# Moving each retention head's gate projection under the head's own chain

## What was changed

The gate's products leave `rproj_gen(h)` and become `rgate_gen(h)`, with the token block as the outer loop. The fill under chain h is now the gate of head h, then head h+1 without its gate. Ahead of chain 0 stand six products fewer. Under chain 7 the fill is the six gate products of head 7 and then eight products of the merge stage.

```diff
@@ rproj_gen
             P.kz[h, c6] = u
             P.add("kz", h, c6, u)
             yield 0.4
+
+    def rgate_gen(h):
         ld = P.load("w_in", win_idx(7168 + 256 * h))
-        for e in range(2):
-            for nb in range(3):
+        for nb in range(3):
+            for e in range(2):
                 u = P.pool(RB, 0, 1)
                 P.sg[h, e, nb] = u
                 P.add("rg", h, e, nb, ld, u)
...
     def rproj_time(h):
-        return 12 * 3.46 + 0.8 + (20.9 if h >= 2 else 0.0)
+        return 6 * 3.46 + 0.8 + (20.9 if h >= 2 else 0.0)
...
     for h in range(7):
-        weave(chain_gen(h), CHAIN_W, rproj_gen(h + 1), rproj_time(h + 1))
+        weave(chain_gen(h), CHAIN_W, itertools.chain(rgate_gen(h), rproj_gen(h + 1)), 6 * 3.46 + rproj_time(h + 1))
...
-    weave(itertools.islice(c7, 5), 5.8, firstc(2), 2 * 3.46)
+    g7 = rgate_gen(7)
+    weave(itertools.islice(c7, 5), 5.8, itertools.islice(g7, 2), 2 * 3.46)
     assert not held_last
     P.add("load_oa", 0, P.oq[6, 2])
-    weave(c7, CHAIN_W - 5.8, firstc(12), 12 * 3.46)
+    weave(c7, CHAIN_W - 5.8, itertools.chain(g7, firstc(8)), 12 * 3.46)
```

## What the kernel has to compute

```python
z = h @ w_in
q_a, k_a, v_a, q_r, k_r, v_r, g_r, gate_a, gate_r = jnp.split(z, IN_OFFSETS, axis=-1)
...
    scores = jnp.einsum('bhcid,bhcjd->bhcij', qc, kc) * dmat[None, :, None]
    inner = jnp.einsum('bhcij,bhcje->bhcie', scores, vc)
    u = jnp.einsum('bhcjd,bhcje->cbhde', kc * zeta[None, :, None, :, None], vc)
    ...
    s_fin, s_prev = lax.scan(step, s0, u)      # s = g_chunk * s + u_c
    cross = jnp.einsum('bhcid,cbhde->bhcie', qc, s_prev) * xi[None, :, None, :, None]
    return (inner + cross).reshape(b, h, L, dv), s_fin
...
o_r = ((o_r - mu) * lax.rsqrt(var + EPS)).transpose(0, 2, 1, 3).reshape(b, L, RET_V)
o_r = (o_r * ret_norm.astype(jnp.float32)).astype(h.dtype) * jax.nn.silu(g_r)
merged = jax.nn.sigmoid(gate_a) * (o_a @ w_ba) + jax.nn.sigmoid(gate_r) * (o_r @ w_br)
return merged @ w_out, k_a, v_a, s_f.astype(h.dtype), s_b.astype(h.dtype)
```

## Baseline

| | before |
|---|---|
| time, median of 3 runs | 3690.43 us |
| profiled execution, its own time | 3696.74 us |
| its span (slowest core; the cores' range) | 3695.7 us (3673.9 to 3695.7) |
| TensorE busy (matmul) | 3368.8 us, 91% |
| VectorE busy | 1087.8 us, 29% |
| ScalarE busy | 720.8 us, 20% |
| 1000 to 1100 us (retention): TensorE, VectorE, ScalarE busy | 98.24, 62.22, 26.93 us |
| 1380 to 1420 us (last chain): TensorE busy, granted clock | 27.23 us of 40, 0.83 |

### One profiled run, no edit

The page is one execution under the profiler, slowest core; times in us unless marked ns, Lnnn a source line. Parts: engine busy times, 40 slices in busy tenths (PEclk is TensorE's granted clock), DMA queues, the critical chain, the costliest instruction groups (busy, mean ns, idle before and its releaser), DMA issues.

```text
span 3695.7 us, 51986 instructions; the slowest of 8 cores (3673.9 to 3695.7 us)
## 1 busy us (share of the span) xinstructions
PE 3368.8 (91%) x19697; PEld 1719.1 (47%) x19697; DVE 1087.8 (29%) x2685; ACT 720.8 (20%) x1454; POOL 221.8 (6%) x417
## 2 busy tenths in 40 slices
PE   2587888898999998979997998999999999999998
PEld 2243555664566554434443443444444444444443
DVE  1354444324666664112122113111012010210104
ACT  3232555552222220001111111100000000100001
POOL 0000000000000000000000000000000000000000
PEclk9898999999999999989998999999999999999999
DMA  9966445332332247989999997999889998899986
GB/s 201 166 120 114 94 77 99 74 75 44 66 69 61 49 82 155 187 160 189 193 177 203 177 177 158 195 171 168 146 151 211 171 168 150 152 216 170 169 146 132
DMA packets 99922, 525.29 MB, mean 142 GB/s; under 512 B 11808, under 2 KB 35296, under 8 KB 41056
## 3 DMA queue, kind: packets, MB, share of 16 engines
q0 software_dynamic: 61392, 422.60, 67.7%
q1 hardware_dynamic: 38288, 99.37, 8.2%
HBM read 902.53 MB, written 41.98 MB: 256 GB/s over the span
## 4 chain that ended last, share of the span: by engine, by line
PE 80%; DMA 13%; DVE 2%; issue 2%; ACT 2%; another core or an unknown queue 1%; DVEq 0%; POOL 0%; ACTq 0%; SPq 0%; POOLq 0%
PE pbk L1127 22%; PE pbk L990 16%; PE pbk L1149 11%; PE pbk L1084 9%; PE pbk L907 5%; PE pbk L982 5%; PE pbk L1106 5%; DMA sb_wsl<-w_mod 4%; DMA sb_wsl<-w_g 3%; PE pbk L965 2%; DMA sb_xsl<-x 2%; PE pbk L939 2%; DMA sb_wsl<-w_in 2%; DMA sb_wsl<-w_u 1%; PE pbk L1159 1%
## 5 line engine op out<-in xcount | busy, mean ns | idle before, releaser
L1127 PE MATMUL pbk<-sb_hT,sb_wsl 128*128 128x512 bf16 x4224 | 921.6, 381 | 24.0 <-DMA sb_wsl<-w_g 20.6
L990 PE MATMUL pbk<-sb_hT,sb_wsl 128*128 128x512 bf16 x3072 | 686.9, 382 | 10.0 <-ACT sb_kzb L1176 3.4
L1127 PEld LDWEIGHTS pbk<-sb_hT,sb_wsl 128*128 128x128 bf16 x4224 | 414.5, 98 | 528.9 <-issue 37.8
L990 PEld LDWEIGHTS pbk<-sb_hT,sb_wsl 128*128 128x128 bf16 x3072 | 300.7, 98 | 359.5 <-issue 21.2
L1149 PE MATMUL pbk<-sb_wsl,sb_hid 128*128 128x512 bf16 x1936 | 418.3, 379 | 0.0
L1402 DVE TENSOR_TENSOR sb_hid<-pbk,sb_su 128x512 bf16<-128x512 f32 x132 | 91.1, 691 | 804.4 <-PE pbk L1127 804.4
L907 PE MATMUL pbk<-sb_wsl,sb_hT 128*128 128x512 bf16 x1152 | 298.9, 403 | 27.1 <-DMA sb_wsl<-w_in 11.1
L1149 PEld LDWEIGHTS pbk<-sb_wsl,sb_hid 128*128 128x128 bf16 x1936 | 189.4, 98 | 228.4
L1176 ACT ACTIVATE sb_pT<-pbk 128x512 bf16<-128x512 f32 x416 | 225.1, 603 | 121.8 <-PE pbk L939 111.2
L1176 ACT ACTIVATE sb_su<-pbk 128x512 bf16<-128x512 f32 x132 | 78.8, 597 | 803.9 <-PE pbk L1127 803.9
L1402 DVE TENSOR_TENSOR sb_tB<-pbk,sb_bcg 128x512 f32<-128x512 f32 x96 | 66.1, 689 | 486.5 <-PE pbk L1149 362.2
(11 more groups left out here) (149 smaller groups left out, 2312.8 us busy)
## 6 DMA issues: line engine op xcount, KB each, us to landing
sb_wsl<-w_in POOLq DMA_DIRECT2D x84, 1024.0 KB, 15.6
sb_wsl<-w_g POOLq DMA_DIRECT2D x66, 1024.0 KB, 22.5
sb_wsl<-w_u POOLq DMA_DIRECT2D x66, 1024.0 KB, 21.8
sb_wsl<-w_d POOLq DMA_DIRECT2D x60, 1024.0 KB, 9.2
sb_wsl<-w_mod POOLq DMA_DIRECT2D x48, 1024.0 KB, 10.8
sb_wsl<-w_ba POOLq DMA_DIRECT2D x24, 1024.0 KB, 18.0
sb_wsl<-w_br POOLq DMA_DIRECT2D x24, 1024.0 KB, 17.0
sb_wsl<-w_out POOLq DMA_DIRECT2D x24, 1024.0 KB, 14.2
```

The costliest lines, as they stand in the source:

```text
L990: ins = mm(pbk[u.b][:], lhsT=wv(ld, 16, 256)[:, k, c0:c0 + 128], rhs=hT[:, k, b * 512:(b + 1) * 512], start=k == 0, stop=k == 15)
L1127: ins = mm(pbk[u.b][:], lhsT=wv(ld, 16, 256)[:, k, e * 128:(e + 1) * 128], rhs=hT[:, k, b * 512:(b + 1) * 512], start=k == 0, stop=k == 15)
```

## Forecast, written ahead of the run

TensorE was taken as the limit in the retention stage. The terms 41 + 12 - 10.9 - 15.6 gave 26.5 us slower, taken as 23 because VectorE may be further along: 3713 us, between 3688 and 3738.

## On the chip

Slower: a run takes 0.75% more time than it did.

The change made the kernel slower: the ratio of its time to the time before is 1.0075, with a 95% interval from 1.006 to 1.009, which is 27.7 us on 3690.43 us. Its three times that count were 3715.65, 3717.14 and 3718.68 us; runs in which one die ran at a lower clock are left out of all comparisons.

A forecast was written before the change was run, and what follows sets the result against it.

The forecast's parts named there:

- A stall of 5.8 us at each of seven boundaries between heads: At each chain's opening, TensorE waits for scaled keys that VectorE and ScalarE write late; about 5.8 us each, 41 us.
- Lower clock: After each boundary's wait the next 16 matmuls take 5.30 instead of 3.62 us; 1.7 us each, 12 us in all.
- The output transposes' waits for the bank of the scaled keys: In the chains, output transposes no longer find their bank held by the scaled keys; 10.9 us back.
- The wait of 12.77 us for the attention output and the slow product behind it: Under the last chain, six gate products ahead of the branch product give that transfer over 20 us more; 15.6 us back.
- The strongest counter-case: VectorE idle at key transposes: boundaries cost 17 us in all, no clock drop, 26.5 us given back win; 3681 us; faster 0.17.

## Afterwards

### Why the prediction was right

The time was forecast at 3713 us (3688 to 3738), slower by 23 us; it came out slower by 27.7 us, ratio 1.0075 (1.006 to 1.009). The main cause is the one forecast. The six gate products had stood between the transposes of a head's keys and its chain, and covered the time in which VectorE and then ScalarE write the scaled keys. After the change TensorE waits 39.2 us for these copies at the start of the eight chains (27.3 us for VectorE's, 11.9 us for ScalarE's). With one gate product of 3.6 us kept behind the transposes, and the other five moved as in the change, these waits fell to 3.2 us, and the stretch from the first retention key to the output projection fell from 846.0 to 813.5 us (819.6 us before the change). The whole kernel was then no faster than before the change: ratio 0.9996 (0.9985 to 1.0008). With the gate left where it was and the key transposes alone put behind it, the kernel took 1.0078 times the time before (1.0049 to 1.0107).

Term by term:

- A stall of 5.8 us at each of seven boundaries between heads, 41 us. The mechanism held, the size was off. At four of the six boundaries of full fill the wait was 4.2 us (2.66 + 1.52), because VectorE was further along than in the trace before: it ended its last normalisation 1.7 us after TensorE's last product of the fill, not 3.4 us. One cost 4.5 us, and the one from head 1 to head 2 cost 1.8 us, behind a wait of 2.1 us for another bank. The boundary from head 0 to head 1, with less fill, cost 7.8 us. Seven boundaries came to 30.8 us (39.2 - 8.4).
- The start of the first chain had no term. Its waits were 8.4 us, since VectorE first builds the decay table, four instructions of 1.2 us, and then the scaled keys. Before the change this spot cost 4.4 us (2.73 us for the scaled copies' bank and 1.65 us for a query's), so about 4 us were missed, which made up for part of the point above.
- Lower clock, 1.7 us behind each boundary, 12 us. Behind the eight openings it came to 13.2 to 14.0 us, between 1.2 and 2.8 us each.
- The output transposes' waits for the bank of the scaled keys, 10.9 us back. They are gone from the list of waits.
- The wait of 12.77 us for the attention output and the slow product behind it, 15.6 us back. It is gone. With head 7's gate alone moved it went as well, and the waits for weights that followed were 1.05 and 2.31 us, so it was not handed on to the weights of the merge stage.
- Not foreseen: the value products stand at the end of the fill, where VectorE is normalising, and wait 9.9 us for its copies of the values.

That 23 us forecast came so close to 27.7 us measured is in part luck: the boundaries were put 10 us too high, and the first chain, the clock and the value products together some 15 us too low. The rest is in smaller waits that went: those of the state steps for VectorE, mostly in the first chain, fell from 6.3 to 1.8 us.

The strongest counter-case was that VectorE would be idle when the key transposes come, so that a boundary costs only the 2.4 us of the copies without a drop of the clock. The trace after shows VectorE busy with the last normalisation until 1.7 us after the transposes ended (1379.5 against 1377.85), and one value tile besides, and the clock did fall.

One idea formed after the result fell on the chip: that the wait belongs to the boundary and goes when the key transposes are made early. With the transposes ahead of the value products the stretch stayed at 842.8 us, since the output transposes then waited 20.5 us for the same copies, through the bank.

### What to carry to other kernels

Filler work has a second job besides filling: what stands between a producer and its first reader hides the eviction. Before moving it, read from the timeline how long the evicting engines take from the end of the transposes until the last copy and leave about that much behind it. After the change it was 4.3 us (1377.85 to 1382.15); with one product kept there the copies ended 3.4 us after the transposes (1348.91 to 1352.35), so that this product of 3.6 us was enough, and five of six could be moved without loss or gain. More is not better: with two products kept the stretch was 818.3 us, not 813.5, as the first of them waited for a bank. Look at the next user of the same PSUM bank as well as at the next reader of the data. The Trainium skill, page "PSUM — Partial Sum Buffer", section "Summary: rules for kernel authors", advises to evacuate promptly; the trace agrees, as with three shared banks and the key transposes made early a late copy became a 3.35 us wait of an unrelated transposition.

### What the runs showed of the hardware

A pair of short waits slows TensorE. After 2.65 + 1.52 us of waiting with one small product between them, the next product took 4.79 to 6.42 us in place of 3.62 (after the change, the six cores with complete records). The granted clock, in the windows of core 6 after the change, with the columns us, TensorE, weight load, VectorE, ScalarE and GpSimd busy, clock, DMA share, GB/s:

```profile
1378.00:1384.00 6.00, 1.73 (x5) 0.78 (x7) 3.55 (x9) 2.33 (x5) 0.25 (x1) 0.79 0.87 157
1384.00:1388.00 4.00, 4.00 (x10) 1.32 (x9) 0.00 (x0) 0.67 (x2) 0.00 (x0) 0.50 0.16 33
1388.00:1392.00 4.00, 4.00 (x21) 2.01 (x20) 1.47 (x3) 1.92 (x5) 0.00 (x0) 0.96 0.00 0
```

The clock is at its lower level, 0.50 of full speed or 1.2 GHz, for the whole stretch from 1384 to 1388, and back at the upper one soon after. The Trainium skill, page "TensorE: Matmul & The Clock Gate", section "What's actually happening", describes a gate with these two levels that depends on how busy the engine has been; the trace agrees, with 0.50 behind the waits and 0.96 soon after. How much a wait costs varied. Before the change a single wait of 1.76 us at an output transposition was followed by two products at full clock (7.07 us), and one of 2.56 us by a product of 5.30 us. With the key transposes alone put last, 0.54 + 1.51 us at the first head cost nothing (3.61 us); with one gate product kept, 1.73 + 1.51 us there were followed by 5.30 us. The same pair of 2.65 + 1.52 us cost between 1.2 and 2.8 us; what decides that is not shown.
